# A transformer step in fp32 split pairs: the MLP's down projection by seven-product blocks over four groups

## What was changed

The down projection becomes 32 further units of the same seven-product scheme: four groups of 16 hidden tiles (two K halves of 8 tiles), each with 8 units of 256 output columns. To make the token-side blocks, VectorE adds four 288-column operations to every unit of the up projection (`f_sums`), and GpSimd stores seven blocks, not two tiles, a unit. On entering a group, seven blocks of 1152 KB are loaded into the places of the seven old blocks, each once the last unit's product that read it is done; blocks 2 to 6 also wait for the next unit's fourth weight block. ScalarE makes their high parts, VectorE their low parts, in between the operands of the group's first unit. Each unit's result is added to the residual, which goes to DRAM and comes back once a group. In the last group squares are taken and summed as units end. TensorE's loop body begins at the fifth unit of a group.

```diff
-    F_d = dram("ffn_scratch", [FF // P, P, TOK])
+    F_d = dram("ffn_scratch", [GROUPS, PRODUCTS, P, 8, HALF])
...
 # SyncE: the loads of w_down, four blocks of 512 KB a unit
+            with sp.Fori(0, GROUPS) as g:
...
+                for u in range(PARTS):
+                    unit_weights(down_load, 4 * PLAIN + PRODUCTS * (PARTS * g + SUMS + u), u)
...
 # GpSimd
+            def f_store(g, k, b):
+                pool.wait_ge(S["f_made"], 8 * g + k + 1)
+                to = F_d[bass.ds(g, 1), :, :, k, :].rearrange("g b p t -> p (g b) t")
+                pool.dma_start(to[:, 0:4, :], Ft[b][:].rearrange("p a (h t) -> p (a h) t", h=2))\
+                    .then_inc(S[f"f_stored{b}"], 16)
+                pool.dma_start(to[:, 4:7, :], Fs[b][:]).then_inc(S[f"f_stored{b}"], 16)
...
+            def block_load(g, j):
+                if j == 0:
+                    for b in range(2):
+                        pool.wait_ge(S[f"f_stored{b}"], 128 * g + 128)
+                pool.wait_ge(S["prod_done"], PRODUCTS * 8 * g + 8 * PLAIN + PRODUCTS * (SUMS - 1) + j + 1)
+                k, dst = BLOCKS[j]
+                pool.dma_start(dst.bitcast(F32) if j in (2, 3, 5) else dst[:].bitcast(F32),
+                               F_d[bass.ds(g, 1), k].rearrange("g p k t -> p (g k) t")).then_inc(S[f"blk_loaded{j}"], 16)
...
+            def later_blocks(g):
+                block_load(g, 1)
+                pool.wait_ge(S["b22_full"], 16 * (SUMS + PARTS * g + PLAIN + 1))
+                for j in range(2, PRODUCTS):
+                    block_load(g, j)
...
 # ScalarE
+            def next_high(g, j):
+                act.wait_ge(S[f"blk_loaded{j}"], 16 * g + 16)
+                act.activation(BLOCKS[j][0], BLOCKS[j][1].bitcast(F32), ACT.Copy).then_inc(S["block_high"], 1)
...
                     operand(u, v, j)
+                    if enter is not None and j != 3:
+                        next_high(enter, j + 1 if j < 3 else j)
+                if leave is not None:
+                    next_high(leave, 0)
...
 # VectorE
+            def f_sums(w, b):
+                f, e = Ft[b], Fs[b]
+                f11, f21, f12, f22 = (f[:, j, HALF * i:HALF * i + HALF] for j in range(2) for i in range(2))
+                dve.wait_ge(S["f_squared"], w + 1)
+                dve.tensor_tensor(e[:, 0, :], f21, f22, ALU.add).then_inc(S["f_summed"], 1)
+                dve.wait_ge(S["f_summed"], 3 * w + 1)
+                dve.tensor_tensor(f21, f11, f21, ALU.subtract).then_inc(S["f_summed"], 1)
+                dve.tensor_tensor(e[:, 1, :], e[:, 0, :], f11, ALU.subtract).then_inc(S["f_summed"], 1)
+                dve.wait_ge(S["f_summed"], 3 * w + 3)
+                dve.tensor_tensor(e[:, 2, :], f12, e[:, 1, :], ALU.subtract).then_inc(S["f_made"], 1)
...
+            def next_low(g, j):
+                high, low_ = BLOCKS[j]
+                dve.wait_ge(S["block_high"], PRODUCTS * g + FIRST_BLOCKS + j + 1)
+                dve.tensor_tensor(low_, low_.bitcast(F32), high.bitcast(F32), ALU.subtract).then_inc(S["block_ready"], 1)
+            def x2_add(g, d, out):
...
+                dve.tensor_tensor(out, Ft[d % 2][:], xt[:], ALU.add).then_inc(S["f_made"], 1)
...
-            def unit(u, v, again=True, more=True):
+            def unit(u, v, again=True, more=True, enter=None, final=None, made=relu_square):
                 n0 = 4 * PLAIN + PRODUCTS * u
                 sum3(u - 1, v - 1, reuse=again)
...
                 c22_out(u - 1, v - 1)
+                if enter is not None:
+                    next_low(enter, 0)
                 low(n0, v, 0, B11)
+                if final is not None and final >= 2:
+                    final_add(final - 2)
                 diff2(u)
+                if enter is not None:
+                    next_low(enter, 1)
                 low(n0 + 1, v, 1, TB)
                 c12_out(u - 1, v - 1)
+                if enter is not None:
+                    next_low(enter, 2)
                 low(n0 + 2, v, 2, TA)
                 diff3(u)
                 c21_out(u - 1, v - 1)
+                if enter is not None:
+                    next_low(enter, 3)
                 low(n0 + 3, v, 3, TA)
-                relu_square(u - 1, v - 1)
+                made(u - 1, v - 1)
                 diff4(u)
                 low(n0 + 4, v, 4, B21)
+                if enter is not None:
+                    next_low(enter, 4)
                 sum2(u, v)
                 low(n0 + 5, v, 5, B22)
+                if enter is not None:
+                    next_low(enter, 5)
                 low(n0 + 6, v, 6, TB)
+                if enter is not None:
+                    next_low(enter, 6)
                 if more:
                     diff1(u + 1)
...
 # TensorE
                     if first:
                         pe.wait_ge(S["block_ready"], ENTRY[j])
+                    elif enter is not None:
+                        pe.wait_ge(S["block_ready"], PRODUCTS * enter + FIRST_BLOCKS + j + 1)
...
-            with pe.Fori(0, FFG // 2) as p:
-                for b in range(2):
-                    group(p, b)
-            square_sum(2 * KT, acc(2))
+            def down_unit(g, d):
+                unit(PARTS * g + SUMS + d, (SUMS + d) % 4, enter=None if d else g)
+            for d in range(4):
+                down_unit(0, d)
+            with pe.Fori(0, GROUPS - 1) as g:
+                for d in range(4, PARTS):
+                    down_unit(g, d)
+                for d in range(4):
+                    down_unit(g + 1, d)
+            for d in range(4, PARTS):
+                down_unit(GROUPS - 1, d)
+            square_sum(KT + 1 + 2 * PARTS - 1, acc(2))
```

More of the change, by code:

```diff
@@ L66 @@
 A_FF = A_WO + 16
[L67 to L71, removed]
 UNITS, PLAIN, PRODUCTS, RING = FF // 256, 2, 7, 4
 SUMS = UNITS - PLAIN
-ALL_PRODUCTS, ALL_OPERANDS = 8 * PLAIN + PRODUCTS * SUMS, 4 * PLAIN + PRODUCTS * SUMS
+GROUPS, PARTS = 4, D // 256
+FIRST_BLOCKS = 12
 def build(nc, x_prompt, x_sample, cache_cmp, cache_sel, cache_win, state_pool, page_table,
@@ L111, in build @@
         B_lo = at("movB_lo", [P, KT, TOK], RM + 36864, F32R)
[L112 to L115, removed]
+        x2T = at("x2T", [P, KT, TOK], RX)
         H = at("hid_in", [P, KT, TOK], RX + 36864)
@@ L237, in build @@
         t1, U2, t5, U3 = (at(n, [P, HALF], RT + 1152 * j) for j, n in enumerate(("t1", "u2", "t5", "u3")))
[L238 to L241, removed]
+        Fs = [at(f"ffn_sum{b}", [P, 3, HALF], RN + 3456 * b) for b in range(2)]
+        xt = at("x2_tile", [P, 2, TOK], RN)
+        yT = [at(f"yT{s}", [P, TOK], RX + 36864 + 2304 * s) for s in range(4)]
+        yn = [at(f"yn{s}", [P, TT, P], RX + 46080 + 2560 * s) for s in range(4)]
+        rF = at("rF", [P, TOK], RX + 56320)
+        tF = at("tF", [P, TOK], RX + 58624)
         PS = ctx.enter_context(nc.psum_tensor("PS", [P, 8, 512], F32))
@@ L480, in _, with unit_weights, down_load @@
                     unit_load(dst, name, j, u, h)
-            with sp.Fori(1, SUMS) as u:
[L482 to L500, removed]
+            def unit_weights(view, n, u):
+                sp.wait_ge(S["op_ready"], n - 6)
+                view(B11, "b11_full", 0, u, 0)
+                sp.wait_ge(S["op_ready"], n - 3)
+                view(B12, "b12_full", 0, u, 1)
+                sp.wait_ge(S["op_ready"], n - 2)
+                view(B21, "b21_full", 1, u, 0)
+                sp.wait_ge(S["op_ready"], n - 1)
+                view(B22, "b22_full", 1, u, 1)
+            with sp.Fori(1, SUMS) as u:
+                unit_weights(unit_load, 4 * PLAIN + PRODUCTS * u, u + PLAIN)
+            down_v = w_down[0].rearrange("(g k j p) n -> p g j k n", k=8, j=2, p=P)
+            with sp.Fori(0, GROUPS) as g:
+                def down_load(dst, sem, j, u, h):
+                    sp.dma_start(dst[:].rearrange("p (k n) -> p k n", n=P).unsqueeze(1),
+                                 down_v[:, bass.ds(g, 1), j, :, 256 * u + P * h:256 * u + P * h + P])\
+                        .then_inc(S[sem], 16)
+                for u in range(PARTS):
+                    unit_weights(down_load, 4 * PLAIN + PRODUCTS * (PARTS * g + SUMS + u), u)
             def y_quad(i):
@@ L766, in _ @@
             x2_store(KT - 1, 1)
[L768 to L776, removed]
@@ new lines, in x2_put, with xt_load, xt_next @@
+            def x2_put(g, d):
+                pool.wait_ge(S["f_made"], UNITS + 8 * g + d + 1)
+                for e in range(2):
+                    pool.dma_start(x2_d[2 * d + e], Ft[d % 2][:, e, :]).then_inc(S[f"f_stored{d % 2}"], 16)
+            def xt_load(d):
+                pool.dma_start(xt[:], x2_d[2 * d:2 * d + 2].rearrange("k p t -> p k t")).then_inc(S["xt_loaded"], 16)
+            def xt_next(g, d):
+                pool.wait_ge(S[f"f_stored{d % 2}"], 32 * (4 * g + 12 + d // 2 + 1))
+                xt_load(d)
@@ new lines, in _ @@
+            BLOCKS = ((0, A11_lo), (5, S2_lo), (4, block_of(H_r, 1, 1)), (1, block_of(H_r, 1, 0)), (2, A12_lo),
```

(211 more changed lines are left out.)

23 lines of the change are left out of this document (7 added, 16 removed).

## The program it belongs to

```python
def merge_and_mlp(x, o_nsa, o_pool, mg, w_br_nsa, w_br_pool, w_o, g_mlp, w_up, w_down):
    m = mg[:, :, 0] * (o_nsa @ w_br_nsa) + mg[:, :, 1] * (o_pool @ w_br_pool)
    x = x + m @ w_o
    h = rmsnorm(x, g_mlp)
    return x + jnp.square(jax.nn.relu(h @ w_up)) @ w_down
...
    y_prompt = rmsnorm(xp, g_final)
    y_sample = rmsnorm(xs, g_final)
```

## Baseline

| what | value |
|---|---|
| time, median of 3 runs | 3221.56 us |
| the profiled execution's own time | 3224.35 us |
| its span in the profile | 3222.9 us |
| mean granted TensorE clock | 0.984 |
| TensorE busy with matmuls, whole span | 3147.7 us (98%) |
| VectorE, ScalarE, GpSimd busy, whole span | 1571.1, 921.1, 329.0 us |
| VectorE busy in 2200 to 2300 us (up projection) | 73.49 us of 100 |
| ScalarE busy in the same stretch | 37.48 us of 100 |
| VectorE busy in 2600 to 2800 us (down projection) | 67.39 us of 200 |
| DMA in 2200 to 2300 us | 124 GB/s, busy share 0.42 |
| DMA in 2300 to 2400 us | 202 GB/s, busy share 0.60 |

### Its profile

One profiled execution on the slowest core, in us unless ns is written; L12 is line 12 of the kernel. 1 busy time (PEld: TensorE's weight loads), 2 busy tenths in 40 slices (PEclk: granted clock), 3 DMA queues, 4 the chain that ended last, 5 costly groups with the idle time before them and its releaser, 6 DMA issues.

```text
span 3222.9 us, 56811 instructions
## 1 busy us (share of the span) xinstructions
PE 3147.7 (98%) x23163; PEld 3043.6 (94%) x23163; DVE 1571.1 (49%) x1788; ACT 921.1 (29%) x1222; POOL 329.0 (10%) x545
## 2 busy tenths in 40 slices
PE   7999999999999999999999999999999999999997
PEld 6999998888888889999999999999999999999996
DVE  5222424554555555343397777777743333333334
ACT  3111223333333332121143333333321112112122
POOL 3720122111111100000000000000000000000000
PEclk7999999999999999999999999999999999999998
DMA  6254463433333324444424434344363323332322
GB/s 184 70 145 122 134 169 83 110 95 89 92 97 105 96 66 135 134 119 130 130 76 134 122 113 127 113 127 121 107 224 109 111 86 107 112 116 78 107 82 68
DMA packets 453789, 366.16 MB, mean 114 GB/s; under 512 B 18349, under 2 KB 423405, under 8 KB 452494
## 3 DMA queue, kind: packets, MB, share of 16 engines
q1 hardware_dynamic: 424358, 266.42, 28.7%
q0 software_dynamic: 29360, 98.76, 10.0%
HBM read 312.80 MB, written 60.28 MB: 116 GB/s over the span
## 4 chain that ended last, share of the span: by engine, by line
PE 93%; DVE 3%; DMA 1%; ACT 1%; issue 1%; SPq 1%; POOL 0%; DVEq 0%; POOLq 0%; ACTq 0%
PE PS L1826 61%; PE PS L2202 20%; PE PS L2039 3%; PE PS L2032 2%; PE PS L2151 1%; PE PS L2018 1%; PE PS L1860 1%; DMA xn<-in_x_sample_dram 1%; PE PS L2020 1%; DVE ffn_lo L1754 1%; PE PS L1906 1%; PE PS L2003 1%; PE PS L2065 0%; PE PS L2121 0%; DVE w_lo L1213 0%
## 5 line engine op out<-in xcount | busy, mean ns | idle before, releaser
L811 ACT ACTIVATE w_hi<-raw 128x2048 fp32r<-128x2048 f32 x158 | 302.6, 1915 | 1087.6 <-PE PS L1826 1059.3
L1826 PE MATMUL PS<-movA_hi,w_hi 128*128 128x288 f32 x2464 | 548.2, 304 | 7.6 <-DVE w_lo L1213 2.5
L1826 PE MATMUL PS<-movA_lo,w_hi 128*128 128x288 f32 x2464 | 531.5, 298 | 0.0
L1826 PE MATMUL PS<-movA_hi,w_lo 128*128 128x288 f32 x2464 | 530.9, 297 | 0.0
L1826 PE MATMUL PS<-ffn_hi,w_hi 128*128 128x288 f32 x2048 | 440.4, 297 | 4.6 <-DVE ffn_lo L1754 3.8
L1826 PE MATMUL PS<-ffn_lo,w_hi 128*128 128x288 f32 x2048 | 439.4, 296 | 0.0
L1826 PE MATMUL PS<-ffn_hi,w_lo 128*128 128x288 f32 x2048 | 439.3, 296 | 0.0
L1213 DVE TENSOR_TENSOR w_lo<-raw,w_hi 128x2048 fp32r<-128x2048 f32 x158 | 360.7, 2283 | 149.3 <-ACT w_hi L811 149.3
L1826 PEld LDWEIGHTS PS<-movA_hi,w_hi 128*128 128x128 f32 x2464 | 399.6, 191 | 27.4 <-issue 21.7
L1826 PEld LDWEIGHTS PS<-movA_lo,w_hi 128*128 128x128 f32 x2464 | 400.8, 191 | 0.0
L1826 PEld LDWEIGHTS PS<-movA_hi,w_lo 128*128 128x128 f32 x2464 | 400.6, 190 | 0.0
(11 more groups left out here) (326 smaller groups left out, 4700.8 us busy)
## 6 DMA issues: line engine op xcount, KB each, us to landing
b<-in_w_up_dram SPq DMA_DIRECT2D x128, 512.0 KB, 4.1
raw<-in_w_down_dram SPq DMA_DIRECT2D x64, 1024.0 KB, 5.4
raw<-in_w_in_dram SPq DMA_DIRECT2D x64, 512.0 KB, 4.9
raw<-in_w_in_dram SPq DMA_DIRECT2D x29, 1024.0 KB, 5.7
ffn_scratch<-ffn_out POOLq DMA_DIRECT2D x32, 576.0 KB, 3.9
ffn_raw<-ffn_scratch POOLq DMA_DIRECT2D x16, 1152.0 KB, 7.6
raw<-in_w_o_dram SPq DMA_DIRECT2D x16, 1024.0 KB, 5.9
mg_scratch<-zT SPq DMA_DIRECT2D x32, 288.0 KB, 2.3
```

Source lines behind the costliest of these rows:

```text
L811: act.activation(w_hi[slot][:], raw[slot][:], ACT.Copy).then_inc(S["split_hi"], 1)
L1826: ins = pe.matmul(dst[:, h, :], w, x[:, k, HALF * h:HALF * h + HALF], start=first and j == 0 and a == 0, stop=last and j == len(ks) - 1 an ...
```

## Forecast, written ahead of the run

TensorE was taken to bound both projections. From 3221.6 us, less 128 for the down stage, plus 52 for four entries and 3 for the tail, came 3149 us; the prediction was 3148 us, between 3128 and 3178.

## Timing with the edit

Faster: a run takes 1.5% less time than it did.

The kernel takes 3169.49 us (median of 4 runs, 3168.34 to 3172.68) beside 3221.06 us for the kernel before: ratio 0.9849, 95% interval 0.9827 to 0.9871, 1.5% faster. The profiled execution took 3168.34 us, its span is 3166.9 us (before 3222.9), 56.0 us less.

What follows compares the result with a forecast made beforehand.

Steps and rivals of the forecast that it cites:

- the entries: Down projection, first unit of each of four groups: about 13 us lost each, four cost 52 us.
- The stage taken out: Down projection with the hand-over before it: 844 us become 716 us of matmuls, 128 us less.
- the hand-over from the up projection and its restart: Before the old down projection: about 19 us of the 128 us saved.
- the tail: After the last product: a two-tile add, square and sum make the end 3 us longer.
- VectorE's work: On entering a group: 33.7 us of operations plus 1.7 us behind them end late, 10.5 us lost.
- hand-overs and a dip of the clock: On entering a group: hand-overs between engines and a clock dip raise the loss from 10.5 to about 13 us.
- the loads: On entering a group: 7.6 us a block, staggered, so VectorE, not DMA, was expected to end the waits.
- The strongest way to no gain: Seven loads and the next unit's weights share DMA badly: each entry loses 33 us or more, 3229 us with the tail.
- Costs forecast as nothing: Up projection: the four sums add 1.8 us to a unit and cost nothing, VectorE staying below 0.85 busy.

## Looking back

### Why the prediction was right in direction and size of the entries, and 21 us too low

The prediction was 3148 us, between 3128 and 3178; the kernel took 3169.49 us, 1.5% less than the kernel before. The main cause of the outcome: the down projection has 5376 matmuls, not 6144, which at 0.133 us is 102 us less TensorE work, and half of it, 53.4 us, is lost again where each of the four groups is entered. There TensorE's last product waits for VectorE, which has more work in that unit (33.7 us) than the unit lasts (22.4 us) and also stands 6 to 7 us for loads of weights and token blocks. With seven eighths of the block loads and block subtractions taken out together, the entries lost 8.3 us and the kernel took 3121.04 us beside 3169.49.

**The stage taken out, forecast 128 us: the step that failed.** The prediction took 844 us for the old down projection and called 19 us of it the hand-over from the up projection and its restart. The old span from the start of the down projection was 827.9 us, so only 112 us go. The 844 us were counted from 2341.1, where the chain of waits leaves TensorE for other engines and a weight load. But TensorE worked on through the up projection's last products until 2357, as its own timeline shows (kernel before):

```profile
2356.72 0.29 PE L2202 MATMUL PS<-a_hi,ring_lo 128*128 128x288 f32 x1
2360.80 0.61 PE L1826 MATMUL PS<-ffn_hi,w_hi 128*128 128x288 f32 x1 [3.78 <-DVE ffn_lo L1754]
```

It stood 4 us there, with 2.3 us lost by a slower pace behind (22 matmuls started about 0.24 us apart in place of 0.133; the granted clock from 2357 to 2366 us is 0.62). The chain names what ended last, not what every engine did; 16 us of the miss are this misreading. Its totals of 52 us for the entries and 3 us for the tail were close: 53.4 and 3.1 us.

**What makes an entry cost 13 us: right sum by luck, half the cause.** The prediction gave 10.5 us of it to VectorE's work, 33.7 us begun 16.5 us into the unit before and followed by a difference and a sum of 1.7 us, gave 2.5 us to hand-overs and a dip of the clock, and gave the loads nothing. Measured, the work with that difference and sum is 33.7 us back to back, not 35.4, and begins 13.6 us into the unit before, not 16.5. So the work alone loses 6.0 us, as the last two entries show in the run whose block loads were cut to an eighth. The rest of the 13 us are loads: in the third entry VectorE idled 7.0 us in its list, 4.0 us for a weight block and 3.0 us for a token block. With the block loads cut to an eighth the kernel took 3148.87 us and the entries lost 25.1 us less in all; with VectorE's block subtractions cut to an eighth instead it took 3146.27 us and they lost 22.5 us less. The work was put too high by 4.5 us, hand-overs and clock by 2.5 us and the loads too low by 7, and these errors cancel. The dip of the clock is there, but adds next to nothing: the last product of the third entry starts 13.1 us late, when VectorE's list is done, and the entry loses 13.2 us. The prediction took a load as 7.6 us each and staggered; in the third entry they took 6.0 to 14.4 us, with 231 GB/s and a DMA share of 0.66 over its 40 us.

**The strongest way to no gain, named as loads crowding out weights, was real and one wait away.** In this kernel five of the seven block loads wait until the fourth weight block of the entered unit is in. With that wait taken out, everything else kept, the kernel took 3212.83 us, 0.9981 of before: most of the gain hangs on it. The prediction put this case at 33 us an entry or more; it came to 25. The weight block took 27.5 us to land, and 12.9 us with the wait in place. The Trainium skill, "DMA: Bandwidth & Descriptors", section on queues, rings and completion order, states that each engine alternates between the queue rows it has work for, packet by packet. This run agrees in that the weight load, though issued before five of the seven block loads, was not served ahead of them: it landed after 27.5 us, while the 1152 KB block loads of that entry took 12.8 us in the median. In the 50 us around it the profile counts 4679 packets with 2.36 MB on the queue of the weights and 1696 with 9.44 MB on that of the blocks. How the packets alternated is not in the trace.

**TensorE's loop.** The prediction left out the jumps back of TensorE's loop over the groups. Two of them cost 1.9 and 1.8 us in mid group. With the loop body begun at the first unit of a group instead of the fifth the kernel took 3164.97 us (3158.79 to 3168.24). The jumps then fall mostly into waits that are there anyway, and the stage was 2.2 us shorter in the trace; set beside the kernel before, 0.9839 and 0.9849, the times do not tell the two forms apart.

**Costs forecast as nothing.** The prediction said that the four sums that VectorE makes in each up unit cost nothing. They raised VectorE's busy time from 73.49 to 80.86 us of 100 and TensorE started 753 matmuls in the 100 us, as before: right.

In sum, by the spans of the two profiled executions: 3222.9 us less 4.0 (stages ahead, not of the change), less 112.2 (827.9 - 715.7), plus 53.4, 3.7 and 3.1 is 3166.9 us. The prediction missed the stage taken out by 16 us, the jumps by 4 us and the entries by 1 us, 21 us together. The 4.0 us gained in the stages ahead do not show in the median times, as the two spans differ from those by about as much (1.3 us before, 2.6 us after).

### What to carry to other kernels

Take an engine's start and end of a stage from its own timeline, and the chain of waits only for what to change; where the chain leaves an engine, that engine may still be busy for as long as its queue of ready work is deep. When a stage refills large tiles between units, add up the per-unit work of every engine in the unit that refills, and put the small load that the next step needs ahead of the large ones by a wait: here that one wait was worth 43 us. Where an engine's list holds both work and waits, take each away alone and then both: here the single gains (22.5 and 25.1 us) add up to about the joint one (45.1 us), which shows that neither hides the other.

### What the runs showed of the hardware

- The DMA engines gave a 512 KB load no preference over seven 1152 KB loads issued around it: 27.5 us to landing, although it was issued ahead of five of them, and 12.9 us when these five were held until it was in. The median of such loads is 5.4 us.
- Moving a stretch from 0.42 to 0.53 DMA share in the up projection changed TensorE's pace by nothing that can be seen.
- A loop's jump back costs an engine time that no wait explains. On TensorE the gap is 1.7 and 1.6 us in mid group in the kernel after, and 2.4 and 3.6 us at two entries with the loop begun there; on VectorE it is 3.2 to 4.1 us when it comes to the jump without being late. In the kernel after, in the third entry, VectorE passed the same place without a gap. Why it differs was not tried.
- The same jump can cost twice as much by the clock: in the kernel after, TensorE went on at a granted clock of 1.00 and lost 1.9 us of the unit; with the block loads cut to an eighth, the first such jump was followed by 15 matmuls 0.24 us apart (granted clock 0.89 from 2640 to 2655 us), and the unit lost 3.6 us.
- The granted clock was 0.87 to 0.91 over the stretches of the first three entries and 0.96 in the fourth, where TensorE stood for 0.3 to 4.5 us at a time, and 1.00 in the stretches between. In the entries 16 to 37 matmuls start about 0.24 us apart in place of 0.133. As the last product waits for VectorE's list in any case, this slower pace takes the place of waits and adds little to an entry.
